# An encoder layer on one Trainium2 core: the S5 lag matrix is copied group by group before TensorE loads it as stationary operand

## The chip, the core and the metric

The kernel runs on one core of one Trainium2 chip. The metric is the device time of one execution in microseconds, from its start to its end on that core. Lower is better. The kernel before was run three times: 624.05, 623.71 and 623.18 us, median 623.71.

## The reference, cut to what matters

One layer of a hybrid encoder on a 512 x 1024 input in float32: RMSNorm, one input projection, three branches (neighbourhood attention, a bidirectional S5 state-space layer, cross-attention into 256 memory tokens), gates, three branch projections, an output projection with a residual, then a mixture of 16 experts, two of them for each token, and a final RMSNorm. The change lies in the S5 branch:

```python
def s5_bidirectional(u, lam_re, lam_im, log_dt, b_re, b_im, c_re, c_im, d_skip, w_glu):
    uf = u.astype(jnp.float32).reshape(bsz, seq, S5_GROUPS, S5_GROUP_CH)      # 16 groups x 16 channels
    y = d_skip... * uf
    for direction in range(2):
        ...                                                                    # discretised ar, ai, bbar
        bu_re = jnp.einsum('bsgc,gpc->bsgp', uf, bbar_re)
        ...
        _, _, x_re, x_im = lax.associative_scan(_complex_linear_combine, ..., reverse=(direction == 1), axis=1)
        y = y + jnp.einsum('bsgp,gcp->bsgc', x_re, c_re[direction]) \
              - jnp.einsum('bsgp,gcp->bsgc', x_im, c_im[direction])
    y = jax.nn.gelu(y.reshape(bsz, seq, S5_WIDTH))
    g = y @ w_glu
    out = g[..., :S5_WIDTH] * jax.nn.sigmoid(g[..., S5_WIDTH:])
```

## The kernel before

All five engines run hand-ordered instruction streams that meet at semaphores. The order of TensorE's stream is a loop over 61 weight chunks `c`: chunk `c` of 512 KB is loaded by SP into one of six `raw` buffers, ScalarE rounds it to `w_hi` (L567), VectorE makes the rest `w_lo = raw - w_hi` (L1016), and TensorE multiplies it with the activations in three products for each k step (L1654 `hi*hi`, L1655 `hi*lo`, L1656 `lo*hi`), each with 512 moving columns. SP loads chunk `c` when `w_lo` of chunk `c - 6` is done, and ScalarE and VectorE work two chunks ahead. Other work of TensorE is put by hand between these chunks: the attention pairs (L1810 scores, L1823 transposes, L1836 weighted values), the transposes of V (L1795), and the parts of S5.

S5 is computed in blocks. The 512 positions are split into T5 = 8 times K5 = 64 steps. The input `u`, packed as `upk`, is a 128 x 64 matrix for each of the 16 groups (8 time offsets by 16 channels on the partitions). `s5_inputs` (L1758) makes what enters the block states, VectorE scans them and rotates them back into `st` (L1182 to L1189, which raises `states` once for each direction), and `s5_outputs` makes the result in PSUM banks 4 and 5 for eight pairs `p` of groups. For each pair there are four products of the states with `ca` (L1771: two directions, real and imaginary, 128 moving columns) and two products of `upk` with the lag matrix `mg` (L1775, 64 moving columns), which holds the effect of the inputs of a block on its own outputs. In float32 each such product is two passes in the trace, with one weight load (LDWEIGHTS) for each pass. `s5_outputs` stands in chunk 20 (`C_S5G`) of TensorE's stream, after five of its eight k steps.

`mg` has 128 partitions and 16 x 128 columns, with the group innermost: column `16 * j + g` is column `j` of group `g`. So the stationary operand of a group, `v(mg, 2 * p + g2, [G5, P])`, is 128 elements that lie 16 elements (64 bytes) apart. It is filled by 15 DMAs that GpSimd issues (L2243, L2245, semaphore `mg_in`). After those GpSimd computes `ca` out of the powers and C (L2259 to L2264, with `pt5` at 144.5 KB as its temporary), raises `ca_ready`, makes the attention masks `maskb` (L2193), waits for `s5_lo`, and adds the masks to the bias table (L2278, L2283). `ca` has each group pair's 128 columns side by side, and so its stationary operand is contiguous.

When both banks are done (`s5_y`), ScalarE copies them out (`take_y`, L746), writes them to DRAM, and SP reads them back transposed into `yT` after chunk 25. GELU and the GLU product follow at chunk 26, and `s5_hi` and `s5_lo`, which lie at 144.5 and 148.5 KB, are written after that. Behind the branches come the output projection, the routing, and the experts, whose weights (3 MB for each) are loaded through nine 1 MB buffers as `e_lo_done` frees them. TensorE transposes the gathered tokens `xg` of each expert with a stationary operand whose elements lie KD = 8 elements (32 bytes) apart (L2046).

Of the kernel before, what the change touches and what calls it, by code (L numbers as in the profile page):

```python
# [19 lines left out]
P = 128  # L20
# [8 lines left out]
G5, CH5, ST5 = 16, 16, 64  # L29
T5 = 8  # L30
K5 = SEQ // T5
# [87 lines left out]
def build(nc, a, out):  # L119
# [3 lines left out]
    def at(name, kb, cols, dt=F32):  # L123

        return nc.alloc_sbuf_tensor_at(name, [P, cols], dt, offset=base + int(kb * 1024))

    def v(t, off, *dims, p0=0, pn=P):

        first = t[p0:p0 + pn, 0:1]
        return bass.AP(tensor=first.tensor, offset=first.offset + off, ap=[first.ap[0]] + [list(d) for d in dims])  # L130
# [13 lines left out]
    def sem(name):  # L144
        if name not in sems:
            sems[name] = ctx.enter_context(nc.semaphore(name))
        return sems[name]
# [59 lines left out]
    mg = at("mg", R0 + 24, G5 * P)  # L207
# [14 lines left out]
    lag0 = at("lag0", R0 + 15, 256)  # L222
    flip = at("flip", R0 + 46, P)
    pt5 = at("pt5", 144.5, 2 * 8 * P)

    merged = at("merged", R0, KD * SEQ)
    gt = at("gt", 42.5, KD * SEQ)
# [124 lines left out]
    def pv(b, off, *dims, p0=0, pn=P):  # L352
        return v(bank[b], off, *dims, p0=p0, pn=pn)
# [207 lines left out]
    def _(act):  # L561
        def hi(c):
            act.wait_ge(sem(f"w_in{c % RAW}"), 16 * (c // RAW + 1))
            dst, _, o = parts_of(c)
            if HL <= c < C_OUT + HL:
                chunk_used(act, c - HL)
            act.copy(v(dst, o, [1, 1024]), v(raw, 1024 * (c % RAW), [1, 1024])).then_inc(  # L567
                sem("w_hi_done"), 1)
# [113 lines left out]
        def exp(p):  # L682

            na, _, i = pair(p)
            act.wait_ge(sem("smax"), p + 1)
            if p >= 2:
                act.wait_ge(sem("p_turned"), p - 1)
            n = window(i)[1] if na else MEM
            for j in range(2):
                so = 8 * (2 * (p % 4) + j)  # L690
                src = v(ssb, 256 * j, [1, n]) if na else pv(2 + j, 0, [1, n])
                ins = act.activation(v(pr, 512 * (p % 2) + 256 * j, [1, n]), src, ACT.Exp, bias=v(soft, so + 1, [1, 1]),  # L692
                                     accum_out=v(soft, so + 2, [1, 1]))
            ins.then_inc(sem("exp"), 1)

        def take_p(p):

            na, _, i = pair(p)
            act.wait_ge(sem("p_turned"), p + 1)
            if p >= 1:  # L700
                act.wait_ge(sem("pv"), p)
            parts = [(n, k) for k, (_, n, _) in enumerate(key_chunks(i))] if na else [(P, 0), (P, 1)]
            if parts[0][0] == parts[1][0]:
                ins = act.copy(v(pts, 0, [1, 512]), pv(4 + p % 2, 0, [1, 512]))
            else:
                for n, k in parts:
                    ins = act.copy(v(pts, P * k, [256, 2], [1, P], pn=n), pv(4 + p % 2, P * k, [256, 2], [1, P], pn=n))
            ins.then_inc(sem("p_taken"), 1)
# [942 lines left out]
    def _(pe):  # L1651
# [29 lines left out]
        def product(g, c, s=0):  # L1681
# [20 lines left out]
            for k in range(ks):  # L1702
                if SLOTS.get(c, 0) == 2 and k == 5:
                    slot(s)
                if c == 14 and k == 2:
                    s5_inputs()
                if c == C_S5G and k == 5:
                    s5_outputs()
                if c == 11 and k == 4:
                    lags()  # L1710
                if g == 0:
                    pe.wait_ge(sem("turn_lo"), k + 1)
                ins = split(pv(g % 2, 0, [1, n]), [v(w, w0 + wk * k + wcol, [1, P]) for w in ws],
                            [v(x, n * k, [1, n]) for x in xs], k == 0, k == ks - 1)
# [48 lines left out]
        def s5_outputs():  # L1763
            pe.wait_ge(sem("states"), 2)
            pe.wait_ge(sem("ca_ready"), 1)
            pe.wait_ge(sem("mg_in"), 16 * (2 * T5 - 1))
            for p in range(8):
                b, o = 4 + p // 4, P * (p % 4)
                for d in range(2):
                    for r in range(2):  # L1770
                        pe.matmul(pv(b, o, [K5, 2], [1, K5]), v(ca, 2048 * r + P * (8 * d + p), [1, P]),  # L1771
                                  v(st[r], (8 * d + p) * 2 * (K5 + 1) + d, [K5 + 1, 2], [1, K5]),
                                  start=d == 0 and r == 0, stop=False)
                for g2 in range(2):
                    ins = pe.matmul(pv(b, o + K5 * g2, [1, K5]), v(mg, 2 * p + g2, [G5, P]),  # L1775
                                    v(upk, K5 * (2 * p + g2), [1, K5]), start=False, stop=g2 == 1)
                if p % 4 == 3:
                    ins.then_inc(sem("s5_y"), 1)
# [328 lines left out]
        with pe.If(needed(pe)):  # L2107
            pe.wait_ge(sem("y_lo"), 4)
            with pe.Fori(0, 3) as j:
                with pe.Fori(0, NE) as e:  # L2110
                    it = NE * j + e + 1
                    pe.wait_ge(sem("ov_g"), 16 * it)
                    for k in range(KD):
                        ins = pe.transpose(pv(4 + k // 4, P * (k % 4), [1, P]), v(xg, k, [KD, P]),
                                           v(ident, 0, [1, P]))
# [3 lines left out]
                    for k in range(KD):  # L2119
                        ins = pe.matmul(pv(0, 0, [1, 512]), v(xtf, P * k, [1, P]), v(eraw[k // 4], FF * (k % 4), [4 * FF, 2], [1, FF]),  # L2120
                                        start=k == 0, stop=k == KD - 1)
                    ins.then_inc(sem("ov_gu"), 1)
                    pe.wait_ge(sem("ov_a"), it)
                    for k in range(2):
                        ins = pe.transpose(pv(6, P * k, [1, P]), v(act_a, P * k, [1, P]), v(ident, 0, [1, P]))
                    ins.then_inc(sem("ov_at"), 1)
                    pe.wait_ge(sem("ov_ac"), it)
                    for n in range(2):
                        for k in range(2):
                            ins = pe.matmul(pv(2 + n, 0, [1, 512]), v(atf, P * k, [1, P]),  # L2130
                                            v(eraw[2], D * k + 512 * n, [1, 512]), start=k == 0, stop=k == 1)
# [25 lines left out]
    def _(pool):  # L2157
        count = [0]

        def link(ins):  # L2160
            ins.then_inc(sem("pool_chain"), 1)
            count[0] += 1
            pool.wait_ge(sem("pool_chain"), count[0])
# [52 lines left out]
        for r in range(2):  # L2216
            pool.memset(v(phase, ph * r, [K5, DP], [1, 1]), 1.0 - r)
            ins = pool.tensor_copy(v(phase, ph * r + 1, [K5, DP], [1, 1]), v(s5s, DP * (18 + r), [1, DP], [0, 1]))
# [34 lines left out]
        for d in range(2):  # L2253
            o = [v(ca, 2048 * r + 1024 * d, [P, 8], [16, 8], [1, 16]) for r in range(2)]
# [7 lines left out]
            link(pool.tensor_tensor(t[1], x[1], y[0], MUL))  # L2262
            pool.tensor_tensor(o[0], o[0], t[0], ADD)
            link(pool.tensor_tensor(o[1], o[1], t[1], SUB))  # L2264
        pool.sem_inc(sem("ca_ready"), 1)

        for kind, p0, pn in ((0, 64, 64), (1, 0, P), (2, 0, 64)):
            mask(kind, p0, pn, 8, -1, 7)
# [6 lines left out]
        for edge, kind in enumerate((0, 2)):  # L2275
            off = 64 * (1 - edge)
            for h in range(NAH):
                ins = pool.tensor_tensor(v(ez_edge[edge], EDGE * h, [1, EDGE]), v(ez, 256 * h + off, [1, EDGE]),  # L2278
                                         v(maskb, 256 * kind + off, [1, EDGE]), ADD)
            ins.then_inc(sem("ez_masked"), 1)  # L2280
        pool.wait_ge(sem("ez_masked"), 2)
        for h in range(NAH):
            ins = pool.tensor_tensor(v(ez, 256 * h, [1, 256]), v(ez, 256 * h, [1, 256]), v(maskb, 256, [1, 256]), ADD)  # L2283
# [70 lines left out]
        for e in range(NE):  # L2354
# [11 lines left out]
            if e in (6, 8):  # L2366
                j = (e - 6) // 2
                ins = pool.tensor_scalar(v(hot_t, SEQ * j, [1, SEQ]), v(tokst, 0, [1, SEQ]), v(rt, 1100 + j, [1, 1]),
                                         None, ALU.is_equal)
# [51 lines left out]
```

## Time and profile before

| | |
|---|---|
| median of three runs | 623.71 us (623.18 to 624.05) |
| span of the profiled execution, first to last instruction | 620.5 us |
| TensorE matmuls busy | 592.2 us, 95% of the span |
| weight loads busy (they overlap the matmuls) | 474.2 us, 76% |
| VectorE, ScalarE, GpSimd busy | 421.4, 324.6, 212.4 us |
| mean granted TensorE clock | 0.990 |
| HBM read and written | 102.08 and 14.75 MB |

The profile shows one execution. Its own time is given as the span alone; the median of the runs is 3.2 us above it. A busy time of TensorE counts the pipelined latency of each matmul, so its rate is read from the distance between the starts of two instructions and not from the length of one. In the chain of work that ended last each step is followed back from the last instruction to what released it.

### The profile page before, as it was taken

What the parts mean: (1) busy time and instruction counts of PE and PEld (TensorE: products, weight loads), DVE (VectorE), ACT (ScalarE), POOL (GpSimd) and SP (SyncE); (2) the same over time, 40 slices, a digit from 0 to 9 for tenths busy, and PEclk for the clock granted to TensorE, in tenths of its full rate; (3) what the DMA queues carried; (4) which work ended last, traced back from release to release, by engine and by line L of the source; (5) the groups of instructions that cost most, each with busy time, mean ns of one, the idle gap of its engine ahead of it and who ended that gap; (6) DMA issues with size and microseconds to landing.
All of it is one profiled execution on the core that took longest, in us unless ns stands there. A gap on an engine that the chain in (4) does not pass through costs nothing.

```text
span 620.5 us, 9153 instructions
## 1 busy us (share of the span) xinstructions
PE 592.2 (95%) x3210; PEld 474.2 (76%) x3210; DVE 421.4 (68%) x790; ACT 324.6 (52%) x539; POOL 212.4 (34%) x234
## 2 busy tenths in 40 slices
PE   6999999999999999999999999999799999999992
PEld 4888788879777767777777888887477788888871
DVE  4898314992487573554842379438789899999967
ACT  5864342231354434454253327234468899899863
POOL 3609987993000900000000000022643974751210
PEclk8999999999999999999999999999999999999997
DMA  9997424210452222122322335974599999999745
GB/s 305 158 243 189 111 69 137 80 57 1 122 151 68 69 77 77 53 69 68 102 69 68 100 91 138 306 287 168 161 350 410 383 379 384 391 380 384 253 108 179
DMA packets 89377, 111.62 MB, mean 180 GB/s; under 512 B 19629, under 2 KB 66895, under 8 KB 89336
## 3 DMA queue, kind: packets, MB, share of 16 engines
q1 hardware_dynamic: 79088, 93.61, 46.5%
q0 software_dynamic: 7280, 15.25, 9.4%
q10 hardware_dynamic: 2968, 2.22, 1.3%
q8 instruction: 24, 0.39, 0.3%
q14 instruction: 17, 0.14, 0.1%
HBM read 102.08 MB, written 14.75 MB: 188 GB/s over the span
## 4 chain that ended last, share of the span: by engine, by line
PE 78%; DVE 8%; DMA 4%; SPq 4%; ACT 3%; issue 2%; DVEq 0%; ACTq 0%
PE bank L1654 21%; PE bank L1656 21%; PE bank L1655 20%; DMA raw<-in_w_mem_kv 3%; PE bank L1836 2%; PE bank L1810 2%; PE bank L1823 2%; PE bank L2046 2%; DVE e_lo L1538 2%; PE bank L1771 1%; SPq L461 1%; DMA xf<-acc_scratch 1%; PE bank L1775 1%; PE bank L1956 1%; ACT e_hi L818 1%
## 5 line engine op out<-in xcount | busy, mean ns | idle before, releaser
L1016 DVE TENSOR_TENSOR w_lo<-raw,w_hi 128x1024 fp32r<-128x1024 f32 x55 | 74.0, 1346 | 105.0 <-ACT w_hi L567 104.5
L1654 PE MATMUL bank<-h_hi,w_hi 128*128 128x512 f32 x320 | 128.2, 401 | 0.2 <-DVE w_lo L1016 0.2
L1656 PE MATMUL bank<-h_hi,w_lo 128*128 128x512 f32 x320 | 124.9, 390 | 0.0
L1655 PE MATMUL bank<-h_lo,w_hi 128*128 128x512 f32 x320 | 124.6, 389 | 0.0
L1538 DVE TENSOR_TENSOR e_lo<-eraw,e_hi 128x2048 fp32r<-128x2048 f32 x47 | 106.9, 2301 | 5.4 <-ACT e_hi L818 5.2
L818 ACT CAST e_hi<-eraw 128x2048 fp32r<-128x2048 f32 x48 | 92.0, 1918 | 7.4 <-PE bank L1656 7.4
L567 ACT CAST w_hi<-raw 128x1024 fp32r<-128x1024 f32 x55 | 57.5, 1046 | 33.9 <-PE bank L1656 33.6
L1656 PEld LDWEIGHTS bank<-h_hi,w_lo 128*128 128x128 f32 x320 | 60.0, 188 | 13.0
L1654 PEld LDWEIGHTS bank<-h_hi,w_hi 128*128 128x128 f32 x320 | 60.2, 188 | 12.4 <-issue 0.7
L1655 PEld LDWEIGHTS bank<-h_lo,w_hi 128*128 128x128 f32 x320 | 60.2, 188 | 11.4
L2288 POOL TENSOR_TENSOR wcf<-wcf,prt 128x160 f32<-128x160 f32 x1 | 0.5, 457 | 195.5 <-DMA wcf<-in_moe_w_fine 195.5
L1654 PE MATMUL bank<-e_hi,xt_hi 128*128 128x512 f32 x128 | 51.8, 405 | 1.9 <-DVE e_lo L1538 1.3
L423 POOL DMA_INDIRECT acc_scratch<-ysb,idx x14 | 31.1, 2225 | 57.0 <-ACT ysb L897 29.5
L1656 PE MATMUL bank<-e_hi,xt_lo 128*128 128x512 f32 x128 | 50.1, 391 | 0.0
L1655 PE MATMUL bank<-e_lo,xt_hi 128*128 128x512 f32 x128 | 50.0, 391 | 0.0
L678 ACT ACTIVATE gt<-bank,bgh 128x512 f32<-128x512 f32 x24 | 16.5, 689 | 43.7 <-PE bank L1656 43.5
L692 ACT ACTIVATE pr<-ssb,soft 128x192 f32<-128x192 f32 (+1 forms) x32 | 15.2, 475 | 30.3 <-DVE soft L1280 30.3
L1654 PEld LDWEIGHTS bank<-e_hi,xt_hi 128*128 128x128 f32 x128 | 24.1, 188 | 8.2 <-DVE e_lo L1538 2.1
L2332 POOL DMA_INDIRECT xg<-h_scratch,idx x16 | 27.9, 1741 | 7.2 <-issue 3.6
L1656 PEld LDWEIGHTS bank<-e_hi,xt_lo 128*128 128x128 f32 x128 | 24.0, 188 | 5.2
L1655 PEld LDWEIGHTS bank<-e_lo,xt_hi 128*128 128x128 f32 x128 | 24.1, 188 | 4.4
L1654 PE MATMUL bank<-e_hi,at_hi 128*128 128x512 f32 x64 | 25.1, 392 | 2.0 <-DVE at_lo L1571 1.1
(407 smaller groups left out, 1238.8 us busy)
## 6 DMA issues: line engine op xcount, KB each, us to landing
raw<-in_w_in SPq DMA_DIRECT2D x40, 512.0 KB, 3.8
eraw<-in_moe_w_gate SPq DMA_DIRECT2D x32, 512.0 KB, 12.0
eraw<-in_moe_w_up SPq DMA_DIRECT2D x32, 512.0 KB, 17.3
eraw<-in_moe_w_down SPq DMA_DIRECT2D x32, 512.0 KB, 12.9
raw<-in_w_out SPq DMA_DIRECT2D x8, 512.0 KB, 3.8
x_sb<-in_x SPq DMA_DIRECT2D x4, 512.0 KB, 5.2
raw<-in_w_mem_kv SPq DMA_DIRECT2D x4, 512.0 KB, 15.8
raw<-in_w_br_na SPq DMA_DIRECT2D x4, 512.0 KB, 3.4
```

What stands on the lines that cost most here:

```text
L423: pool.indirect_dma_start(out=acc_dram, out_offset=bass.IndirectOffsetOnAxis(ap=v(idx, 2 * e, [1, 1]), axis=0), in_=v(ysb, D * (e % 2), [1 ...
L567: act.copy(v(dst, o, [1, 1024]), v(raw, 1024 * (c % RAW), [1, 1024])).then_inc(sem("w_hi_done"), 1)
L678: ins = act.activation(v(gt, SEQ * m, [1, SEQ]), pv(g % 2, 0, [1, SEQ]), ACT.Tanh, scale=0.5, bias=v(bgh, KD * branch + m, [1, 1]))
L692: ins = act.activation(v(pr, 512 * (p % 2) + 256 * j, [1, n]), src, ACT.Exp, bias=v(soft, so + 1, [1, 1]), accum_out=v(soft, so + 2, [1, 1]))
L818: act.copy(v(e_hi[dst], 0, [1, 2048]), v(eraw[j], 0, [1, 2048])).then_inc(sem("e_hi_done"), 1)
L1016: dve.tensor_tensor(v(l_, o, [1, 1024]), v(raw, 1024 * (c % RAW), [1, 1024]), raw32(v(h_, o, [1, 1024])), SUB).then_inc(sem("w_lo_done"), 1)
L1538: dve.tensor_tensor(v(e_lo[dst], 0, [1, 2048]), v(eraw[j], 0, [1, 2048]), raw32(v(e_hi[dst], 0, [1, 2048])), SUB).then_inc(sem("e_lo_done" ...
L1654: pe.matmul(dst, w[0], x[0], start=first, stop=False)
L1655: pe.matmul(dst, w[0], x[1], start=False, stop=False)
L1656: return pe.matmul(dst, w[1], x[0], start=False, stop=last)
L1810: ins = pe.matmul(pv(2 + j, 0, [1, n]), x, y, start=True, stop=True)
L2332: pool.indirect_dma_start(out=v(xg, D * (e % 3), [1, D]), out_offset=None, in_=h2_dram, in_offset=bass.IndirectOffsetOnAxis(ap=rows, axis= ...
```

## The change

GpSimd gets two more instructions behind `ca`. Each copies the columns of eight groups of `mg` into a new tile `mgc`, reading with a step of 64 bytes and writing 1024 contiguous elements on each partition. `mgc` is 8 KB for each partition at 144.5 KB, where `pt5` was. `ca_ready` is now raised by these two copies (values 1 and 2) and no longer right behind `ca`. The wait for `mg_in` moves from TensorE to GpSimd. TensorE waits for `ca_ready` 1 at its start and for `ca_ready` 2 ahead of pair 4, and reads the stationary operand of each group contiguously.

```diff
+    mgc = at("mgc", 144.5, G5 * P)
...
         def s5_outputs():
             pe.wait_ge(sem("states"), 2)
             pe.wait_ge(sem("ca_ready"), 1)
-            pe.wait_ge(sem("mg_in"), 16 * (2 * T5 - 1))
             for p in range(8):
                 b, o = 4 + p // 4, P * (p % 4)
+                if p == 4:
+                    pe.wait_ge(sem("ca_ready"), 2)
...
-                    ins = pe.matmul(pv(b, o + K5 * g2, [1, K5]), v(mg, 2 * p + g2, [G5, P]),
+                    ins = pe.matmul(pv(b, o + K5 * g2, [1, K5]), v(mgc, P * (2 * p + g2), [1, P]),
                                     v(upk, K5 * (2 * p + g2), [1, K5]), start=False, stop=g2 == 1)
...
-        pool.sem_inc(sem("ca_ready"), 1)
+        pool.wait_ge(sem("mg_in"), 16 * (2 * T5 - 1))
+        for half in range(2):
+            pool.tensor_copy(v(mgc, 1024 * half, [P, 8], [1, P]), v(mg, 8 * half, [1, 8], [G5, P])).then_inc(
+                sem("ca_ready"), 1)
+        pool.wait_ge(sem("ca_ready"), 2)
```

## Rows read from the trace of the kernel before

**Rows 1.** The page: span, TensorE's share, and the chain that ended last by engine.
```profile
span 620.5 us, 9153 instructions
PE 592.2 (95%) x3210; PEld 474.2 (76%) x3210; DVE 421.4 (68%) x790; ACT 324.6 (52%) x539; POOL 212.4 (34%) x234
...
PE 78%; DVE 8%; DMA 4%; SPq 4%; ACT 3%; issue 2%; DVEq 0%; ACTq 0%
```

**Rows 2.** Busy time of each engine in three stretches (PE, PEld, DVE, ACT, POOL, clock, DMA).
```profile
140.10:154.50 14.40, 14.40 (x99) 14.33 (x98) 3.86 (x10) 1.02 (x4) 4.76 (x6) 1.00 0.00 1
154.50:165.40 10.90, 10.90 (x62) 8.16 (x62) 3.70 (x10) 5.64 (x11) 0.00 (x0) 1.00 0.28 84
...
455.00:600.00 145.00, 141.69 (x690) 117.22 (x689) 137.01 (x123) 126.26 (x136) 69.62 (x52) 1.00 0.94 347
```

**Rows 3.** Instructions of TensorE in order of time: start, length.
```profile
142.06 0.44 PE L1771 MATMUL bank<-st_re,ca 128*128 128x128 f32 x2
142.33 0.39 PE L1771 MATMUL bank<-st_im,ca 128*128 128x128 f32 x2
142.56 0.39 PE L1771 MATMUL bank<-st_re,ca 128*128 128x128 f32 x2
...
143.00 0.98 PE L1775 MATMUL bank<-upk,mg 128*128 128x64 f32 x4
143.82 0.44 PE L1771 MATMUL bank<-st_re,ca 128*128 128x128 f32 x2
```

**Rows 4.** Weight loads of the S5 outputs, in order of time.
```profile
140.13 0.41 PEld L1771 LDWEIGHTS bank<-st_re,ca 128*128 128x128 f32 x2
...
142.67 0.30 PEld L1771 LDWEIGHTS bank<-st_im,ca 128*128 128x128 f32 x2
142.89 0.51 PEld L1775 LDWEIGHTS bank<-upk,mg 128*128 128x128 f32 x2
...
143.31 0.53 PEld L1775 LDWEIGHTS bank<-upk,mg 128*128 128x128 f32 x2
...
143.75 0.32 PEld L1771 LDWEIGHTS bank<-st_re,ca 128*128 128x128 f32 x2
```

**Rows 5.** Weight loads by line and shape: busy us, mean ns of one, idle before.
```profile
L2046 PEld LDWEIGHTS bank<-ident,xg 128*128 128x128 f32 x128 | 15.5, 191 | 3.0 <-DMA xg<-h_scratch,idx 2.9
...
L1775 PEld LDWEIGHTS bank<-upk,mg 128*128 128x128 f32 x32 | 7.6, 307 | 0.0
...
L1771 PEld LDWEIGHTS bank<-st_re,ca 128*128 128x128 f32 x32 | 5.0, 194 | 0.1
...
L2078 PEld LDWEIGHTS bank<-ident,act_a 128*128 128x128 f32 x32 | 4.4, 139 | 2.1
```

**Rows 6.** The chain that ended last, in order of time: start, us, what.
```profile
152.78 0.95 PE bank L1771 x8
153.73 0.81 PE bank L1775 x4
154.54 0.29 PE bank L1654
...
412.71 1.70 PE bank L1956 x16
```

**Rows 7.** Instructions of GpSimd in order of time.
```profile
105.58 0.62 POOL L2243 DMA_DIRECT2D mg<-stk  x1
...
131.09 2.41 POOL L2263 TENSOR_TENSOR ca<-ca,pt 128x1024 f32<-128x1024 f32 x1
133.44 3.38 POOL L2264 TENSOR_TENSOR ca<-ca,pt 128x1024 f32<-128x1024 f32 x1
137.06 5.39 POOL L2193 TENSOR_SCALAR_AFFINE_SELECT maskb<-maskb 64x256 bf16<-64x256 bf16 x6 [0.24 <-POOL ca L2264]
```

**Rows 8.** Groups of GpSimd by line and shape.
```profile
L2260 POOL TENSOR_TENSOR pt<-pw,ct 128x1024 f32<-128x1024 f32 x2 | 4.1, 2036 | 0.0
...
L2228 POOL COPY decay<-s5s 128x1024 f32<-128x1024 f32 x1 | 1.0, 1042 | 0.2 <-POOL phase L375 0.2
```

**Rows 9.** Instructions of VectorE in order of time.
```profile
133.26 1.31 DVE L1016 TENSOR_TENSOR w_lo<-raw,w_hi 128x1024 fp32r<-128x1024 f32 x1
...
135.10 0.67 DVE L1183 TENSOR_TENSOR turned_z<-bank,phase 128x512 f32<-128x512 f32 x1
137.14 0.69 DVE L1189 TENSOR_TENSOR st_re<-bank,turned_z 64x512 f32<-64x512 f32 x1
...
139.05 0.69 DVE L1189 TENSOR_TENSOR st_im<-bank,turned_z 64x512 f32<-64x512 f32 x1
...
140.75 1.22 DVE L1016 TENSOR_TENSOR w_lo<-raw,w_hi 128x1024 fp32r<-128x1024 f32 x1
```

**Rows 10.** Who waited for the end of the S5 outputs, and what follows it (ScalarE, VectorE, GpSimd).
```profile
154.57 1.07 ACT L746 COPY ypk<-bank 128x512 f32<-128x512 f32 x2 [10.27 <-PE bank L1775]
...
158.36 1.23 DVE L1016 TENSOR_TENSOR w_lo<-raw,w_hi 128x1024 fp32r<-128x1024 f32 x1 [13.21 <-ACT w_hi L567]
...
201.11 5.05 POOL L2278 TENSOR_TENSOR ez_first<-ez,maskb 128x192 f32<-128x192 f32 x8 [55.47 <-DVE s_lo L1233]
```

## The prediction

> **What bounds the kernel now.** I read the page first. Its chain of work that ended last lies on TensorE for 78% of the span, and TensorE's matmuls are busy for 95% of it [rows 1]. So a microsecond taken out of TensorE's stream is worth a microsecond, if the stretch it is taken from is on that chain and nothing further on has a start of its own. The second view, the busy time by stretch, says so for the S5 outputs: from 140.1 to 154.5 us TensorE is busy for 14.40 of 14.40 us at a granted clock of 1.00, while VectorE has 3.86 us of work, ScalarE 1.02 us, and the DMA engines nothing [rows 2]. The third, the chain in order of time, runs through this stretch without a gap: 0.95 us of `ca` passes, 0.81 us of `mg` passes, again and again, and then the next projection product [rows 6]. The reader is to see there that eight `ca` passes cost 0.95 us and four `mg` passes, with half as many moving columns, cost 0.81 us.
>
> **What the stretch costs, pass by pass.** In the order of time the `ca` products start 0.23 us apart, with two passes each (142.33, 142.56), or about 0.1125 us for a pass. The same point of the next pair comes at 143.82 against 142.06, so a pair costs 1.76 us [rows 3]. The weight loads show where it goes: the four loads of `mg` reach from 142.89 to the next load of `ca` at 143.75, which is 0.86 us or 0.215 us each [rows 4]. The eight of `ca` take the rest, 1.76 - 0.86 = 0.90 us, or 0.1125 us each. One load of `mg` lasts 307 ns and one of `ca` 194 ns, 113 ns longer for the same 128 x 128 float32 operand [rows 5]. The pitch differs by 0.10 us, almost the same. So the load, and not the matmul, sets the pitch of the `mg` passes, and its excess is about one more contiguous load.
>
> **What the change removes.** There are 8 pairs with 4 passes, 32 passes. What will a contiguous pass with 64 moving columns cost? No row has exactly this form. The upper bound is the `ca` pass, with the same stationary shape and 128 moving columns: 0.1125 us [rows 3]. The lower bound is L1956, with a contiguous float32 128 x 128 stationary operand and only 20 moving columns: 16 passes in 1.70 us, 0.106 us [rows 6]. Even 20 moving columns don't bring it lower, so both are set by the load, and 64 columns must lie between. I take 0.108 us. A pair then costs 0.90 + 0.43 = 1.33 us, and the saving is 32 x (0.215 - 0.108) = 3.4 us, with bounds of 32 x 0.1025 = 3.3 us and 32 x 0.109 = 3.5 us.
>
> Is it the step that makes the load long? `ca` and `mg` differ in the step of the stationary operand (4 against 64 bytes) and in the moving width, and the width is smaller where the load is longer. A second pair of rows speaks for the step: of the transposes, which have one pass each, those that load `xg` at a 32-byte step take 191 ns for a load, and those that load the contiguous `act_a` take 139 ns [rows 5]. A wide step costs there too, 52 ns.
>
> The Trainium skill, in "TensorE: Matmul & The Clock Gate", section "LDWEIGHTS (loading the stationary operand)", gives a load as columns divided by 1.2 GHz, some 107 ns for 128, and says that the number of columns is what matters. Read as holding for any step, it would leave nothing to save here and the time would stay at 623.7 us. This trace agrees with its 107 ns for the contiguous passes (106 to 112 ns) and disagrees for `mg`, which has 128 columns as well and takes 215 ns [rows 4, 6].
>
> **What the change adds.** GpSimd's copies start where its first mask select starts now, at 137.06 us [rows 7]. The moved wait for `mg_in` costs GpSimd nothing: the last of the 15 transfers was issued at 105.58 us, more than 30 us earlier [rows 7]. No row shows a copy that reads at a 64-byte step. From below it is the copy of 128 x 1024 from a broadcast source, 1.04 us; from above the longest two-input operation on 128 x 1024, 3.38 us [rows 7, 8]. Of these it is nearest to the copy, with a more awkward source; a two-input product with 64-byte blocks takes 2.04 us where nothing disturbs it [rows 8]. I take 1.6 us for each: the first half at 138.7 us, the second at 140.3 us.
>
> The Trainium skill ("GPSIMD Engine Reference", section "Performance pitfalls for Q7 kernels") puts reads with a step over 8 bytes at half as much again for each element, which on the 1.04 us row would be an estimate of 1.6 us. No row before shows it, and by this figure the sum would be the same as by any value under 3 us.
>
> Now what hides them. TensorE loads its first `ca` operand at 140.13 us, behind the projection's fifth k step [rows 4]. Its other wait, `states`, ends at 139.05 + 0.69 = 139.74 us [rows 9]. So the first copy may last 140.1 - 137.06 = 3.0 us before TensorE waits at all. The second half is wanted at pair 4, at 140.1 + 4 x 1.33 = 145.4 us, which allows 8.4 us for both. At 1.04 us, 1.6 us or 3.0 us for each the cost on the path is zero; at 3.38 us it is 0.3 us. The added wait at pair 4 holds back all of TensorE's stream behind it, but is met by then. The wait that TensorE loses had long been met and gives nothing.
>
> Behind the copies GpSimd has the mask selects and then waits 55.47 us for `s5_lo` until 201.11 us [rows 10]. A delay of 3.2 us there (2.1 to 6.8 us by the bounds) is swallowed by that wait. Were that cover gone, the masked bias would come as much later. No transfer is queued on GpSimd between, and SP's queue isn't touched.
>
> Can the copies slow VectorE, whose `states` has only 0.4 us to spare? The four operations at L1189 run from 137.14 us under the copies, each with one operand in PSUM. Now they take 0.69 us beside a select of GpSimd, and L1183 at 135.10 us, also with one operand in PSUM, took 0.67 us beside the two-input operation of GpSimd on `ca` [rows 7, 9]. So I take nothing. What does collide is L1016: the operation of GpSimd at 133.44 us, under the L1016 at 133.26 us, lasted 3.38 us where the one before it took 2.41 us [rows 7, 9]. The next L1016 comes at 140.75 us, behind both copies, or costs the second half a microsecond that it has.
>
> **What comes behind.** The saving must travel to the end. ScalarE has waited 10.27 us for these passes, and VectorE's next `w_lo` comes 13.21 us late for the same reason [rows 10]; both start when TensorE is done and keep their distance to it. Between 154.5 and 165.4 us TensorE is busy for all of 10.90 us [rows 2], so it needs nothing that would now come too late. The round trip of `y` through DRAM starts with ScalarE's copy and moves along. The weight chunks and expert weights are loaded as buffers are freed by work behind TensorE, so their issue moves too. With the experts the DMA engines are busy for 94% of the time [rows 2], but there TensorE is busy for 141.69 of 145.00 us, and the loads begin earlier by the same amount.
>
> **Sum.** 620.5 - 3.4 = 617.1 us for the span. The runs' median is 3.2 us above the span, and this I keep: 623.7 - 3.4 = 620.3 us. A difference of 0.2% (1.25 us) is about what a measurement of this kernel can tell from none.
>
> **Rivals.** *Given back by the experts* (9%): the stretch at 94% DMA use is bound by the loads, and they start at moments that don't move fully. For it: 347 GB/s and 0.94 of the DMA engines. Against it: TensorE's 98% there, and every load's release. With half of the saving lost it ends at 622.0 us. *The step isn't the cause* (6%): the load is long by its place or by alternating two groups in a bank, the pitch stays at 0.215 us, and the time is 623.7 us. Against it stand the `xg` loads. *The saving is larger* (5%): the first projection product behind the `mg` passes also starts sooner, or the smaller moving width lets a pass go below 0.10 us; at 0.08 us it would be 32 x 0.135 = 4.3 us and 619.4 us. *GpSimd comes too late* (4%, slower): each copy takes t. TensorE stalls t - 3.0 us at pair 0, and past t = 5.4 us as much again less 5.4 at pair 4, together 2t - 8.4. It loses the whole saving at t = 5.9 us and is measurably slower from 6.5 us on; at 8 us for each the time is 620.3 + 7.6 = 627.9 us. Against it: the longest operation of this size takes 3.38 us.
>
> **How the numbers follow.** The forecast, a saving of 3.0 to 3.8 us that is kept, has 76%. Its own range is 619.9 to 620.9 us, with the 0.4 us by which the three runs scatter. Taking in a fifth of the saving given back and a slightly larger one, I give 619.6 to 621.3 us. Faster has the forecast, the larger saving, and most of the partly lost one, 88%; the same has the idle step and a rest of the partly lost, 8%; slower has the late GpSimd, 4%.
>
> **What the profile after would show.** L1775's loads at about 190 ns in place of 307. Pairs 1.33 us apart. Two copies of GpSimd of 128 x 1024 at 137.1 us with 1.0 to 3.0 us each, and no wait of TensorE ahead of L1771. The S5 outputs end near 151.2 us. ScalarE's wait at L746 is 6.9 us. The wrong prediction would show as a load still over 300 ns, as a wait of TensorE for `mgc`, as `states` later than 139.8 us, or as waits of TensorE for weights behind 455 us.

## The result and the profile after

The changed kernel takes 618.98 us (median of six runs, 618.36 to 619.98) against 624.36 us (median of six, 623.18 to 626.43) for the kernel before. The ratio is 0.9922, with a 95% interval of 0.9909 to 0.9936, so 4.9 us faster by the ratio; the two medians differ by 5.4 us, which the interval holds too. The forecast was 620.3 us with a range of 619.6 to 621.3 us. The sign and the mechanism came as forecast; the time lies 0.6 us below the range.

The profiled execution has a span of 617.2 us, 3.3 us less than before, where the prediction's sum was 617.1 us. So close a match is partly luck, since other executions of the changed kernel at the same granted clock of 0.990 have spans of 616.9 to 619.0 us. The weight loads by line and shape answer to [rows 5]: the loads of `mgc` now last as long as those of `ca`, 192 ns in place of 307 ns.

```profile
L2048 PEld LDWEIGHTS bank<-ident,xg 128*128 128x128 f32 x128 | 15.5, 191 | 2.6 <-DMA xg<-h_scratch,idx 2.6
...
L1773 PEld LDWEIGHTS bank<-st_re,ca 128*128 128x128 f32 x32 | 4.9, 192 | 0.1
...
L1777 PEld LDWEIGHTS bank<-upk,mgc 128*128 128x128 f32 x32 | 4.2, 192 | 0.0
```

TensorE in order of time, answering to [rows 3], gives the pitch of the pairs:

```profile
141.76 0.44 PE L1773 MATMUL bank<-st_re,ca 128*128 128x128 f32 x2
142.04 0.39 PE L1773 MATMUL bank<-st_im,ca 128*128 128x128 f32 x2
...
142.71 0.56 PE L1777 MATMUL bank<-upk,mgc 128*128 128x64 f32 x4
143.10 0.44 PE L1773 MATMUL bank<-st_re,ca 128*128 128x128 f32 x2
```

A pair comes 1.34 us after the one before it (141.76 to 143.10), where it took 1.76 us. The weight loads of the same stretch answer to [rows 4]: four loads of `mgc` reach from 142.60 to 143.04 us, 0.11 us each.

```profile
142.60 0.53 PEld L1777 LDWEIGHTS bank<-upk,mgc 128*128 128x128 f32 x4
143.04 0.19 PEld L1773 LDWEIGHTS bank<-st_re,ca 128*128 128x128 f32 x1
```

GpSimd in order of time answers to [rows 7]. The copies start at 137.17 us and take 1.97 us each, so the first half is ready at 139.1 us and the second at 141.1 us:

```profile
133.74 3.37 POOL L2266 TENSOR_TENSOR ca<-ca,pt 128x1024 f32<-128x1024 f32 x1
137.17 3.90 POOL L2269 COPY mgc<-mg 128x1024 f32<-128x1024 f32 x2
141.23 8.56 POOL L2195 TENSOR_SCALAR_AFFINE_SELECT maskb<-maskb 64x256 bf16<-64x256 bf16 x10 [0.16 <-POOL mgc L2269]
```

VectorE under the copies, answering to [rows 9], isn't slowed. Each of these operations takes 0.67 to 0.70 us, as before, and `states` is done at 139.34 + 0.69 = 140.03 us, ahead of TensorE's first `ca` product at 140.48 us:

```profile
137.43 0.69 DVE L1190 TENSOR_TENSOR st_re<-bank,turned_z 64x512 f32<-64x512 f32 x1
...
139.34 0.69 DVE L1190 TENSOR_TENSOR st_im<-bank,turned_z 64x512 f32<-64x512 f32 x1
```

ScalarE, answering to [rows 10], begins 3.23 us earlier than before (151.34 against 154.57), and VectorE's next `w_lo` as well (155.13 against 158.36):

```profile
151.34 1.08 ACT L747 COPY ypk<-bank 128x512 f32<-128x512 f32 x2 [6.73 <-PE bank L1777]
...
155.13 1.22 DVE L1017 TENSOR_TENSOR w_lo<-raw,w_hi 128x1024 fp32r<-128x1024 f32 x1 [9.66 <-ACT w_hi L568]
```

From there to the end the two traces stay about this far apart, and the spans differ by 3.3 us. So the pair of traces explains 3.3 us. What remained was why the measured difference is 4.9 us.

### The profile page after: what moved, and what is told of

Its sections match the earlier page's. It is cut to its first block, busy times and chain, and to the rows that moved or that the text cites. A ratio compares the mean times of both kernels' runs of the same rounds, so it can differ in the third digit from the quotient of the medians.

```text
span 617.2 us, 9155 instructions
## 1 busy us (share of the span) xinstructions
PE 588.9 (95%) x3210; PEld 470.6 (76%) x3210; DVE 422.4 (68%) x790; ACT 324.5 (53%) x539; POOL 217.1 (35%) x236
## 4 chain that ended last, share of the span: by engine, by line
PE 83%; DVE 7%; ACT 3%; issue 2%; DMA 2%; SPq 1%; POOL 1%; ACTq 1%; DVEq 0%; POOLq 0%
PE bank L1655 23%; PE bank L1657 22%; PE bank L1656 22%; PE bank L1838 2%; PE bank L1812 2%; PE bank L1825 2%; PE bank L2048 2%; DVE e_lo L1539 2%; PE bank L1773 1%; DMA xf<-acc_scratch 1%; PE bank L1678 1%; ACT e_hi L819 1%; DVE w_lo L1017 1%; PE bank L1958 1%; SPq L549 1%
```

## The experiments

### The same two kernels again

The kernel before was run again as a kernel of its own, five rounds, with no edit.

> The kernel before, unchanged. Both theories expect a ratio of 1.000 within 0.002. Theory one (the S5 saving of 3.35 us is all there is, and the measured 4.9 us holds scatter): this execution's span may lie anywhere from 620.5 to 623 us and its stretches differ from those of the first trace in small amounts everywhere. Theory two (the kernel before loses another 1.5 us in some later stretch in most executions, and the first profiled one was lucky): the span is 621.5 to 623 us, and one stretch, most likely that of the experts from 455 to 600 us, holds the difference.

Measured: ratio 1.0006 (0.9994 to 1.0018), as it must be. The profiled execution has a span of 623.6 us, 3.1 us more than the first one of the same kernel. The busy time by stretch says where: of these rows the column before the last two is the granted clock. First the kernel before, first trace, then the repeat.

```profile
0.00:30.00 30.00, 24.62 (x116) 18.66 (x117) 19.45 (x52) 20.94 (x36) 15.46 (x33) 0.94 1.02 236
...
440.00:470.00 30.00, 25.92 (x136) 19.72 (x137) 25.64 (x40) 16.37 (x19) 15.21 (x15) 1.00 0.83 291
```

```profile
0.00:30.00 30.00, 24.38 (x108) 18.19 (x109) 18.60 (x51) 19.40 (x33) 15.45 (x33) 0.89 1.00 233
...
440.00:470.00 30.00, 25.96 (x135) 18.94 (x135) 25.16 (x48) 16.25 (x17) 14.55 (x14) 0.94 0.81 289
```

The granted clock is 0.89 in place of 0.94 in the first 30 us, and 0.94 in place of 1.00 between 440 and 470 us, around the first expert. In both places TensorE has come from stretches with gaps. The first `mg` product comes 1.8 us later than in the first trace (142.9 against 141.1 us), the first transpose of `act_a` behind the second place 2.7 us later (460.2 against 457.5 us), and the end 3.1 us. The S5 stretch is the same in both. So neither theory was quite right: the difference isn't spread over everything, and isn't a property of the kernel before either. Most of it, 2.7 of the 3.1 us, arises up to the two places where the granted clock differs: an execution runs TensorE at the lower of its two clocks at other moments than the next.

> The changed kernel, unchanged. Theory one: with five rounds beside the kernel before the ratio comes back towards 1 - 3.35 / 622 = 0.9946. Theory two: it stays at 0.992, about 4.9 us.

The changed kernel (no edit), five rounds on the same chip as the repeat of the kernel before: 620.58 us, ratio 0.9939 (0.9923 to 0.9955). That is nearer to theory one's 0.9946 than to 0.992, and the interval just excludes the 0.9922 of the first comparison. Its profiled execution has a span of 620.6 us at a clock of 0.985; the first one had 617.2 us at 0.990. In this repeat the clock is low in the same stretches as in the repeat of the kernel before (0.89 in the first 30 us, 0.94 between 440 and 470 us), and those two spans differ by 3.1 us. The clock isn't all that moves the span, though. TensorE also waits here for ScalarE's `pr` in the attention, as it does for 0.3 us in the next repeat, and in the first trace of the changed kernel it doesn't:

```profile
169.82 0.70 PE L1812 MATMUL bank<-kmT,qxT 64*128 64x256 f32 x4 [0.37 <-ACT pr L693]
```

A third comparison, later on the same chip:

> The changed kernel once more, on whatever chip comes up. If the true difference is 3.35 us in the S5 outputs and 0.45 us outside the span, and the rest of the first comparison was the granted clock, the ratio is 1 - 3.8 / 623.7 = 0.9939 within 0.0015. If the first comparison was nearer to the truth it is 0.992.

Measured: 620.23 us against 623.27 us, ratio 0.9949 (0.9932 to 0.9965). The repeats give 0.9939 and 0.9949, and the first 0.9922 lies just below both of their intervals.

Each execution comes with its span and its granted clock. All that were listed with a span, pooled, but for a single one of the kernel before on another chip (span 622.8 us, 2.09 us outside it):

| | executions | mean time | mean span | time less span |
|---|---|---|---|---|
| before | 58 | 623.90 | 621.79 | 2.03 to 2.20 |
| changed | 18 | 619.97 | 618.31 | 1.59 to 1.75 |
| before, clock 0.990 / 0.988 | 14 / 10 | | 621.26 / 622.51 | |
| changed, clock 0.990 / 0.988 | 7 / 5 | | 618.03 / 619.00 | |

The mean times differ by 3.93 us: 3.48 us in the span (3.2 and 3.5 us at equal clock) and 0.45 us outside it. The second part is as regular as the first: the two columns of "time less span" don't overlap.

### The copies without their use

```diff
-                    ... v(mgc, P * (2 * p + g2), [1, P]),
+                    ... v(mg, 2 * p + g2, [G5, P]),
```

> Both copies of GpSimd and all the new waits stay, and TensorE still reads the lag matrix at the 64-byte step. Theory one (the whole gain is the load pitch): ratio 1.000, pairs 1.76 us apart, a span like that of the kernel before. Theory two (1.5 us of the gain come from the changed times on GpSimd and the moved waits, whatever TensorE reads): ratio 0.9976, 1.5 us less.

Measured: 623.3 us, ratio 0.9996 (0.9982 to 1.001). The loads last 310 ns, as before, and the profiled span is 620.8 us at a clock of 0.990, against 620.5 us of the kernel before at 0.990. Theory one holds inside the span, to within the scatter of the executions (a mean span of 622.1 us in 12 against 622.0 us in the 41 of the kernel before beside them): the copies and the new waits cost and give nothing there, and the pitch of the loads is the whole gain. But in all 12 executions the time less the span is 1.59 to 1.75 us, the value of the changed kernel. So the 0.45 us don't hang on what TensorE reads. The mean time of these 12 is 0.3 us under that of the 41, with a standard error of 0.4 us: it agrees with 0.45 us and is too coarse to show it.

### The step of the stationary operand

Three kernels lay `mgc` out with 8, 4 and 2 groups interleaved, so that the step is 32, 16 and 8 bytes. Shown for `s` groups:

```diff
-            pool.tensor_copy(v(mgc, 1024 * half, [P, 8], [1, P]), v(mg, 8 * half, [1, 8], [G5, P])).then_inc(
+            pool.tensor_copy(v(mgc, 1024 * half, [s * P, 8 // s], [s, P], [1, s]),
+                             v(mg, 8 * half, [s, 8 // s], [G5, P], [1, s])).then_inc(
...
-                    ... v(mgc, P * (2 * p + g2), [1, P]),
+                    ... v(mgc, P * s * ((2 * p + g2) // s) + (2 * p + g2) % s, [s, P]),
```

> The copy lays eight groups' columns interleaved, so that the stationary operand is read at a 32-byte step. Theory one (any step of 32 bytes or more doubles the read, as the longer loads of the gathered tokens suggest): loads of 300 ns and more, pairs 1.76 us apart, ratio 1.000. Rival (the doubling begins between 32 and 64 bytes): loads of 192 ns, pairs 1.34 us apart, and the ratio of the changed kernel.

> Four groups interleaved: the stationary operand is read at a 16-byte step. Theory one (a load is slow as soon as its elements aren't side by side): loads of more than 300 ns and pairs 1.76 to 1.84 us apart, as at 32 and 64 bytes. Rival (two or more elements must share a stretch of 16 bytes, and only steps of 16 bytes and more pay): the same numbers here, and fast loads at 8 bytes. Second rival (the cost begins between 16 and 32 bytes): 192 ns and 1.34 us.

> Two groups interleaved: an 8-byte step. Theory one (only contiguous is fast): loads over 300 ns, pairs at least 1.76 us apart. Rival (two elements within 16 bytes are enough): 192 ns and 1.34 us, and a span as that of the changed kernel, 617 to 620 us by the granted clock.

The loads by shape, first with a 32-byte step, then 16 bytes, then 8 bytes:

```profile
L1777 PEld LDWEIGHTS bank<-upk,mgc 128*128 128x128 f32 x32 | 8.2, 329 | 0.0
```

```profile
L1777 PEld LDWEIGHTS bank<-upk,mgc 128*128 128x128 f32 x32 | 8.1, 325 | 0.0
```

```profile
L1777 PEld LDWEIGHTS bank<-upk,mgc 128*128 128x128 f32 x32 | 4.4, 197 | 0.0
```

| step, bytes | mean load, ns | pair, us | a pass of L1777, us | one copy, us |
|---|---|---|---|---|
| 4 (changed kernel) | 192 | 1.34 | 0.110 | 1.97 |
| 8 | 197 | 1.37 | 0.117 | 1.09 |
| 16 | 325 | 1.82 | 0.230 | 1.04 |
| 32 | 329 | 1.84 | 0.235 | 1.04 |
| 64 (kernel before) | 307 | 1.76 | 0.215 | none |

The pair is read from the starts as above; the pass is a quarter of the pair less 0.90 us. For the 8-byte step, in order of time:

```profile
141.40 0.44 PE L1773 MATMUL bank<-st_re,ca 128*128 128x128 f32 x2
...
142.77 0.44 PE L1773 MATMUL bank<-st_re,ca 128*128 128x128 f32 x2
```

The 32-byte run has a ratio of 1.0001 (0.999 to 1.0012): not faster than before, as theory one had it there. Between 8 and 16 bytes the load changes from one price to twice that price, so "only contiguous is fast" falls, and so does a limit between 16 and 32 bytes. The Trainium skill, "SBUF — State Buffer", section "Door 1: The DMA port swizzle", has lines of 16 bytes that want two hits each. By that rule 8 bytes would be free and 16 bytes not, and these runs agree with it. The same note calls a step of 4 float32 free, and there the 325 ns decide against it. That 64 bytes are a little cheaper than 32 and 16 is measured and not explained.

Not every float32 load pays this price. In the kernel before, the transposes of `xg` load at a 32-byte step as well:

```profile
478.98 0.97 PEld L2046 LDWEIGHTS bank<-ident,xg 128*128 128x128 f32 x8
479.87 0.19 PEld L1654 LDWEIGHTS bank<-e_hi,xt_hi 128*128 128x128 f32 x1
```

Eight loads take 479.87 - 478.98 = 0.89 us, so 0.11 us each, the pitch of a contiguous load. One of them lasts 191 ns, where one of the contiguous `act_a` lasts 139 ns, but that doesn't lengthen the pitch. So the doubled price is shown for the products of `s5_outputs`, which take two passes each, and not for transposes, which take one. Why the two differ is open.

The spans of the two single runs, 621.5 us (16 bytes, clock 0.994) and 618.0 us (8 bytes, 0.991), go with this.

### GpSimd late

Each copy is made three times, and only the last two raise the semaphore:

```diff
+        for again in range(2):
+            for half in range(2):
+                link(pool.tensor_copy(v(mgc, 1024 * half, [P, 8], [1, P]), v(mg, 8 * half, [1, 8], [G5, P])))
         for half in range(2):
             pool.tensor_copy(v(mgc, 1024 * half, ...)).then_inc(sem("ca_ready"), 1)
```

> GpSimd makes both copies three times, and only the last two raise the semaphore, so the first half is ready after five copies of 1.96 us and five links of some 0.1 us, at 137.2 + 10.2 = 147.4 us. Theory one (TensorE waits exactly for the first half, and the cover is what I took it for): TensorE stands from about 140.4 to 147.4 us, 7 us, the second half is there in time at pair 4, and the span is 617.2 + 7 = 624.2 us at a granted clock of 0.990. Rival (a part of such a wait is made up behind, since ScalarE and VectorE get ahead): under 622 us. A gap this long may also lower the granted clock behind it, which would add up to 2 us.

Measured: 630.71 us, span 629.1 us. TensorE waited 7.36 us for the first half, as theory one has it, and nothing was made up. But the span grew by 11.9 us over 617.2 us. In order of time:

```profile
140.12 0.39 PE L1657 MATMUL bank<-h_hi,w_lo 128*128 128x512 f32 x1
147.87 0.77 PE L1773 MATMUL bank<-st_re,ca 128*128 128x128 f32 x2 [7.36 <-POOL mgc L2272]
...
150.46 0.74 PE L1773 MATMUL bank<-st_re,ca 128*128 128x128 f32 x2
```

The first pair behind the wait takes 2.59 us (147.87 to 150.46) in place of 1.34 us. The busy time by stretch shows the granted clock:

```profile
136.00:140.10 4.10, 4.10 (x20) 3.04 (x19) 4.02 (x7) 2.51 (x3) 3.98 (x3) 1.00 0.00 0
140.10:147.80 7.70, 0.41 (x2) 0.00 (x0) 6.51 (x10) 1.02 (x4) 7.51 (x5) 0.71 0.00 0
147.80:151.00 3.20, 3.13 (x15) 3.16 (x16) 0.07 (x1) 0.00 (x0) 2.90 (x3) 0.50 0.02 5
151.00:154.00 3.00, 3.00 (x17) 3.00 (x17) 0.00 (x0) 0.00 (x0) 2.43 (x5) 0.56 0.00 0
154.00:157.00 3.00, 3.00 (x29) 3.00 (x29) 0.00 (x0) 0.00 (x0) 2.42 (x5) 1.00 0.00 0
...
452.00:457.00 5.00, 3.50 (x13) 2.65 (x14) 2.72 (x9) 2.41 (x3) 3.86 (x5) 0.70 0.77 206
```

The clock fell while TensorE stood and was at its lower level, 1.2 GHz, for the first passes behind it. The eight pairs took 161.33 - 147.87 = 13.5 us in place of 10.8 us, so 2.6 us more. With the wait that is 10.0 us of the 11.9 us; the clock of 0.70 around 455 us has a part in the rest, but such a fall is also in the two repeats, where nothing is late. So a wait of 7.36 us costs more than its length. At the 5.9 us for each copy, from which the prediction took a late GpSimd to eat up the saving, the longer of two waits would be 2.9 us. Whether one as short as that lowers the clock isn't shown. The first four copies took 8.82 us, 2.2 us each in place of 1.97 us; one of them lay under VectorE's `w_lo` operation, and the longer time fits the collision that the prediction read from [rows 7, 9].

### The 0.45 us outside the span

Only the wait moved, no copy:

```diff
-            pe.wait_ge(sem("mg_in"), 16 * (2 * T5 - 1))
...
+        pool.wait_ge(sem("mg_in"), 16 * (2 * T5 - 1))
         pool.sem_inc(sem("ca_ready"), 1)
```

> The kernel before with only the wait for the lag matrix moved from TensorE to GpSimd, and no copy. It asks where the 0.45 us come from by which the changed kernel's time outside the span is shorter (1.58 to 1.75 us in place of 2.03 to 2.20 us, in every execution). Theory one (it hangs on TensorE having one instruction less or on where its instructions lie): 1.65 us outside the span here. Rival (it hangs on GpSimd's two more instructions or on its longer stream): 2.1 us. Both expect the span of the kernel before.

Measured: 623.99 us with a span of 621.9 us, so 2.09 us outside. The moved wait has no part in it, by this one execution.

The kernel before with two copies that nobody reads, GpSimd's wait added and TensorE's kept:

```diff
+        pool.wait_ge(sem("mg_in"), 16 * (2 * T5 - 1))
+        for half in range(2):
+            link(pool.tensor_copy(v(pt5, 1024 * half, [P, 8], [1, P]), v(mg, 8 * half, [1, 8], [G5, P])))
         pool.sem_inc(sem("ca_ready"), 1)
```

> The kernel before with both copies of GpSimd, written over the temporary of the lag stage and read by nobody; TensorE keeps its wait and its 64-byte step. Theory one (the 0.45 us outside the span come with GpSimd's longer stream): 1.65 us outside the span, the span of the kernel before, ratio 0.9993. Rival (they need TensorE's stream changed as well): 2.1 us and 1.000. For the times inside the span both expect nothing: the copies are hidden.

Measured: ratio 1.0007 (0.9994 to 1.0021), 1.58 to 1.75 us outside the span in all ten executions. The ratio of 0.9993 isn't reached, because the copies aren't hidden in this layout: `ca_ready` is raised only behind both of them, at 136.42 + 4.02 = 140.44 us. TensorE's products came 0.23 us apart, so its next one was due at 139.62 + 0.23 = 139.85 us, and it starts at 140.59 us, just behind the copies. The trace names no releaser for it ("issue"), so that it waited for them is read from these times:

```profile
136.42 4.02 POOL L2267 COPY pt<-mg 128x1024 f32<-128x1024 f32 x2
```

```profile
139.62 0.39 PE L1656 MATMUL bank<-h_hi,w_lo 128*128 128x512 f32 x1
140.59 0.46 PE L1771 MATMUL bank<-st_re,ca 128*128 128x128 f32 x2 [0.58 <-issue]
```

The 0.7 us lost there are more than the 0.45 us outside. In the changed kernel the first half alone releases TensorE, and this doesn't arise. And with two writes of one column in place of the copies:

```diff
+        for half in range(2):
+            link(pool.memset(v(pt5, half, [1, 1]), 0.0))
         pool.sem_inc(sem("ca_ready"), 1)
```

> The kernel before with two writes of one column on GpSimd in place of the copies. Theory one (what counts is the length of GpSimd's stream of instructions, not what they do): 1.65 us outside the span. Rival (it is the copies themselves): 2.1 us. The span is that of the kernel before at the same granted clock, 620.5 to 624 us.

Measured: 623.7 us with a span of 622.0 us, 1.70 us outside. So two more instructions on GpSimd, copies or writes of one column, make the time around the span 0.45 us shorter. That it comes with them is shown, for the writes by one execution; what the chip does in that time is open, since no record of the profile lies there. Whether two more instructions on another engine would do the same wasn't run.

## Why the prediction missed

*The saving in the S5 outputs.* Right, in mechanism and in size. Predicted were 0.108 us for a pass, 1.33 us for a pair and 3.4 us in all; measured were 0.110 us, 1.34 us, and 8 x (1.76 - 1.34) = 3.4 us. That the step of the operand, not the moving width, sets the load is shown by the series of steps, where nothing else at L1777 changes. The second pair of rows that the prediction read for the step, `xg` against `act_a`, was weaker than it took it for: the load lasts 52 ns longer there, but its pitch is 0.11 us all the same. The sum for the span, 617.1 us, met 617.2 us, the last tenths by luck.

*The copies.* Costed at 1.6 us each between bounds of 1.04 and 3.38 us; they take 1.97 us. The term was too small and had no effect, since 3.0 us were covered. The estimate of 1.6 us from the Trainium skill's page "GPSIMD Engine Reference", section "Performance pitfalls for Q7 kernels", was low as well: single elements at a 64-byte step cost 1.97 us, 1.9 times the 1.04 us of the broadcast copy, and runs of four or eight neighbours cost 1.04 us.

*What hides them.* Right: TensorE didn't wait, `states` wasn't late, ScalarE and VectorE moved with TensorE (6.73 us of ScalarE's wait, 6.9 us predicted), and GpSimd's wait for `s5_lo` took up the delay. The copies that TensorE doesn't read cost nothing where the first half alone releases it.

*Given back by the experts.* Didn't happen: with 0.94 of the DMA engines busy both before and after, the 3.2 us at 151 us are 3.3 us at the end.

*From the span to the time.* Here the prediction failed, at the step "The runs' median is 3.2 us above the span, and this I keep". That number isn't one quantity. It held 2.1 us that lie around the span in every execution of the kernel before, and some 1.1 us by which the one profiled execution happened to be quicker than the runs beside it. The 2.1 us don't stay: they are 1.65 us in the changed kernel. The 1.1 us are scatter between executions, which moves the span of the kernel before from 620.0 to 624.1 us; the granted clock has a part in it, but doesn't account for all, as at a clock of 0.990 these spans average 621.3 us and not 620.5 us. In the changed kernel the same difference between median and profiled span is 618.98 - 617.2 = 1.8 us in place of 3.2 us, and this makes up the miss of 1.3 us. The range was made for a scatter of 0.4 us, read from three runs, and didn't even hold that in full: a saving of 3.0 to 3.8 us and 0.4 us on either side give 619.5 to 621.1 us, not 619.9 to 620.9 us. The measured time lies outside of that too.

The repeats show the forecast time to be near the centre (620.58 and 620.23 us against 620.3 us) and the first 618.98 us to be a set of quick executions: its six had a mean of 619.10 us, the other twelve 620.41 us. The forecast saving of 3.4 us is all the same 0.5 us short of the 3.93 us of all executions, mostly by the 0.45 us outside the span. So of the measured 4.9 us, 3.4 us are the predicted saving, 0.45 us is the part outside the span that no step had, and the rest, 1.0 us, is that the first set of the changed kernel was quick beside that of the kernel before. Why it was quick is open. The mean granted clock doesn't tell: at 0.990 the first set has spans of 616.9 to 617.5 us and the repeats 618.4 to 619.0 us. TensorE's wait for `pr`, 0.3 and 0.4 us in the two repeats and none in the first trace, is one piece of it. The spans of the first set of the kernel before aren't listed.

*The late GpSimd* as a rival was priced without the clock. Its 2t - 8.4 us gives the wait and not the time: the run with the wait of 7.36 us lost 11.9 us against the changed kernel's first trace.

No version was shown to beat the changed kernel. The 8-byte step makes the copies 0.9 us shorter each and TensorE's pairs 0.03 us longer; as the copies are hidden, nothing is gained by it; its single time of 619.65 us lies among those of the changed kernel.

## What to carry to other kernels

For a float32 stationary operand look at the distance between its elements: in these products a 128-column load has a pitch of 0.11 to 0.12 us with 4 or 8 bytes and one of 0.22 to 0.24 us with 16, 32 or 64 bytes, and with few moving columns this pitch is the cost of the product. Read the pitch from the distance between two starts before changing a layout: the transposes at a 32-byte step have a longer load and the same pitch. A copy on an engine that would wait anyway is free up to the time at which TensorE asks for it, and past that it costs its lateness, and after a long wait (7.36 us here) TensorE's clock behind it. Such a copy should release its reader as soon as the first part is ready: with one release behind both copies TensorE lost 0.7 us. When a forecast goes from one profiled span to a median of runs, split the difference into what lies around the span in every execution and how quick this execution was beside the others, and let the range hold both.

## What the runs showed of the hardware that was not expected

- In the products of `upk` the load's price jumps between a step of 8 and of 16 bytes (197 to 325 ns) and falls again a little at 64 bytes (307 ns). In the transposes of `xg` a step of 32 bytes leaves the pitch at 0.11 us.
- GpSimd's copy of 128 x 1024 takes 1.04 us where it reads four or eight neighbours at a time, 1.09 us with pairs, and 1.97 us with single elements 64 bytes apart.
- Two more instructions on GpSimd shorten the time outside the span from about 2.1 to about 1.65 us, in every execution of every kernel that had them.
- The granted clock fell at different places in executions of one kernel: 0.89 or 0.94 in the first 30 us, and 0.94 or 1.00 between 440 and 470 us. In the two traces of the kernel before, 2.7 of the 3.1 us between the spans arise up to there.
